# Streaming encoder scan on eight cores: mixing and splitting of the next tile's rows moved to the end of a step, values from the first level on, sample state loaded a step sooner

**Profiler page.** The page is one execution under the profiler, slowest core; times in us unless marked ns, Lnnn a source line. Parts: engine busy times, 40 slices in busy tenths (PEclk is TensorE's granted clock), DMA queues, the critical chain, the costliest instruction groups (busy, mean ns, idle before and its releaser), DMA issues. The chain is left out here.

```text
span 1709.6 us, 45034 instructions; the slowest of 8 cores (1682.7 to 1709.6 us)
## 1 busy us (share of the span) xinstructions
PE 1424.4 (83%) x19020; PEld 1054.7 (62%) x19144; DVE 1079.7 (63%) x1966; ACT 863.2 (50%) x1707; POOL 418.9 (24%) x312
## 2 busy tenths in 40 slices
PE   4999999999559478898999999978874898698787
PEld 3666666665435357776777777767773455476545
DVE  5888888867577466676666767556645442446452
ACT  5777777755453244454555555423443323545433
POOL 1111111101037153334333434134410233000021
PEclk8999999999779789999999999967997999698799
DMA  7254444465862522333322322244245612812241
GB/s 209 101 198 149 149 149 149 146 225 185 261 220 88 143 82 77 88 88 91 89 77 77 97 81 77 77 112 155 90 149 188 223 58 73 232 61 87 91 150 43
DMA packets 132961, 217.28 MB, mean 127 GB/s; under 512 B 53740, under 2 KB 55564, under 8 KB 132760
## 3 DMA queue, kind: packets, MB, share of 16 engines
q1 hardware_dynamic: 132760, 214.39, 39.5%
HBM read 152.48 MB, written 61.88 MB: 125 GB/s over the span
## 5 line engine op out<-in xcount | busy, mean ns | idle before, releaser
L1695 ACT CAST a_tu<-a_pm 128x512 f16<-128x512 f32 (+1 forms) x198 | 115.2, 582 | 238.2 <-PE a_pu L1485 233.8
L1841 DVE TENSOR_TENSOR a_sc<-a_psc,masks 128x512 f32<-128x512 f32 (+1 forms) x136 | 84.4, 662 | 135.4 <-PE a_psc L1451 124.4
L1889 DVE TENSOR_TENSOR a_mp<-a_pm,masks 128x512 f16<-128x512 f32 (+1 forms) x198 | 127.6, 670 | 51.9 <-PE a_pm L1473 51.4
L1783 POOL TENSOR_TENSOR a_sc<-a_sc,masks 128x512 f32<-128x512 f32 (+1 forms) x68 | 98.6, 1449 | 251.3 <-DVE a_sc L1841 251.3
L673 POOL TENSOR_TENSOR a_rn<-a_clip,a_minus_half 128x8 f32<-128x8 f32 x34 | 55.7, 1638 | 389.7 <-DVE a_clip L737 389.7
L835 PE MATMUL a_pk<-a_wk,a_mix_high 128*128 128x512 f32 x256 | 149.3, 583 | 0.0
L1622 PE MATMUL a_pch<-wv,a_mix_high 128*128 128x512 f32 x208 | 123.2, 593 | 23.3 <-POOL a_mix_low L1805 23.3
L1483 PEld LDWEIGHTS a_pm<-a_tu,a_mp 128*128 128x128 f16 (+1 forms) x1584 | 103.3, 100 | 47.9 <-issue 26.4
L1483 PE MATMUL a_pm<-a_tu,a_mp 128*128 128x64 f16 (+1 forms) x1584 | 123.7, 197 | 10.9 <-DVE a_mp L1889 10.8
L1485 PE MATMUL a_pu<-a_mp,a_tu 128*128 128x64 f16 (+1 forms) x1584 | 122.2, 196 | 4.6 <-issue 4.5
L1695 ACT CAST a_tu<-a_pu 128x512 f16<-128x512 f32 (+1 forms) x198 | 116.8, 590 | 0.0
(11 more groups left out here) (442 smaller groups left out, 4203.4 us busy)
## 6 DMA issues: line engine op xcount, KB each, us to landing
factors<-a_stage SPq DMA_DIRECT2D x110, 256.0 KB, 2.4
a_wr<-in_a_w_in SPq DMA_DIRECT2D x8, 2048.0 KB, 10.1
a_xs<-in_x_tiles SPq DMA_DIRECT2D x20, 516.0 KB, 4.4
tok_k<-a_kh SPq DMA_DIRECT2D x34, 256.0 KB, 3.6
tok_b<-a_bh SPq DMA_DIRECT2D x34, 256.0 KB, 3.9
early_fac_a<-factors SPq DMA_DIRECT2D x17, 512.0 KB, 4.1
early_fac_sb<-factors SPq DMA_DIRECT2D x17, 512.0 KB, 4.5
early_fac_k<-factors SPq DMA_DIRECT2D x17, 512.0 KB, 5.5
```

Of the source, the lines that this page charges most:

```text
L1695: last = nc.scalar.copy(half_cols(tu[t % 2][0:w, group[g], i, 0:w], b, i), src)
L1783: nc.gpsimd.tensor_tensor(a, a, m["ident"][0:w, 0:w].unsqueeze(1).to_broadcast([w, 4, w]), ALU.subtract).then_inc(nega_ready, 1)
L1841: nc.vector.tensor_tensor(sc[0:w, 0:2 + t % 2:1 + t % 2, 4 * q + e:4 * q + 4:2, 0:w], psc[e][0:w, :].rearrange("p (i k c) -> p i k c", i=2 ...
L1889: nc.vector.tensor_tensor(half_cols(mp[l][0:w, group[g], 0:w], b, 1), pm[g][0:w, 0:HH * w // 2].rearrange("p (h n c) -> p h n c", h=HH, c= ...
```

**Old kernel.**

| | us |
|---|---|
| time, median of 3 runs | 1712.66 (1706.9 to 1715.77) |
| the profiled execution's own time | 1711.34 |
| its span on the slowest core (core 2) | 1709.6 |
| spans of all eight cores | 1682.7 to 1709.6 |
| TensorE busy | 1424.4 (83%) |
| VectorE busy | 1079.7 (63%) |
| ScalarE busy | 863.2 (50%) |
| GpSimd busy | 418.9 (24%) |
| granted TensorE clock, mean of the span | 0.914 |

**Reference program.**

```python
xprev = jnp.concatenate([shift0[:, None, :], x[:, :-1]], axis=1)
dx = xprev - x
xr, xw, xk, xv, xa, xg = (x + dx * mu[j] for j in range(6))
v = xv @ w_in[2]
...
def step(S, inp):
    r_t, w_t, k_t, v_t, kk_t, a_t = inp
    sa = jnp.einsum('bhvk,bhk->bhv', S, -kk_t)
    S = (S * w_t[:, :, None, :] + sa[..., None] * (kk_t * a_t)[:, :, None, :]
         + v_t[..., None] * k_t[:, :, None, :])
    return S, jnp.einsum('bhvk,bhk->bhv', S, r_t)
```

**Change tried.**

`mix_rows(t + 1)` on VectorE stands between `take_residual(t)` and `take_corrected(t)`, where it stood after level 0 of the tile's own step. ScalarE's two copies (`split_mix`) stand after its copies of the `x` products of the step before, where they stood after its level 0 copies. The first tile's mixing and splitting stand ahead of the loop. The value products are spread from slot 3, where they were spread from slot 5. The state of the sample is loaded in the step before the sample's, where it was loaded in the sample's own step, just ahead of its factors.

```diff
--- before.py
+++ after.py
@@ -1251,7 +1251,7 @@
 
         FILLS = 4
         QUADS = NH // 4
-        SA_SLOT, P_SLOT, V_SLOTS = 1, 3, (5, 23)
+        SA_SLOT, P_SLOT, V_SLOTS = 1, 3, (3, 23)
         FULL_RS, FULL_SA, FULL_O, FULL_P = (0, 8), (8, 10), (12, 16), (17, 20)
 
         SCORE_SLOTS = (3, 7, 11, 15)
@@ -1369,8 +1369,6 @@
                 if t == PRE:
 
                     sp.wait_ge(v_filled, 2 * PRE)
-                    sp.wait_ge(mix_ready, PRE)
-                    sp.dma_start(st_sample, io["state0"]).then_inc(s0_loaded, 16)
 
                 wait(sp, o_filled, nth(t) - 1)
                 for dst, g in ((fac_b, B_), (fac_kr, K_), (fac_r, R_)):
@@ -1391,6 +1389,10 @@
 
                     sp.wait_ge(mix_ready, t + 1)
                     load_x(t + 1)
+                if t == PRE - 1:
+
+                    sp.wait_ge(mix_ready, PRE)
+                    sp.dma_start(st_sample, io["state0"]).then_inc(s0_loaded, 16)
                 if t < TILES:
 
                     wait(sp, p_filled, t)
@@ -1695,6 +1697,14 @@
                         last = nc.scalar.copy(half_cols(tu[t % 2][0:w, group[g], i, 0:w], b, i), src)
                     last.then_inc(tu_taken[g], 1)
 
+            def split_mix(t):
+
+                act.wait_ge(mix_ready, t + 1)
+                wait(act, v_filled, t * 2)
+                nc.scalar.copy(mix_high[:, :, :], mix[:, :, :]).then_inc(high_ready, 1)
+                act.wait_ge(high_ready, t + 1)
+                nc.scalar.copy(mix_rough[:, :, :], mix_high[:, :, :].bitcast(F32)).then_inc(rough_ready, 1)
+
             def take(c, dst, ready, scale=1.0):
                 w = width(c)
                 for i in range(2):
@@ -1729,13 +1739,6 @@
                             act.wait_ge(cor_ready, TILES * 4)
                             cuts.take_high(act, 0)
                     if t < PRE:
-                        if l == 0:
-
-                            act.wait_ge(mix_ready, t + 1)
-                            wait(act, v_filled, t * 2)
-                            nc.scalar.copy(mix_high[:, :, :], mix[:, :, :]).then_inc(high_ready, 1)
-                            act.wait_ge(high_ready, t + 1)
-                            nc.scalar.copy(mix_rough[:, :, :], mix_high[:, :, :].bitcast(F32)).then_inc(rough_ready, 1)
                         if l == 3:
                             take_v(1)
                         if l == 5:
@@ -1759,6 +1762,8 @@
                 if t < TILES:
                     act.wait_ge(x_filled, t + 1)
                     take(t, xs, x_ready)
+                if t + 1 < PRE:
+                    split_mix(t + 1)
                 if c >= PRE:
 
                     act.wait_ge(d_ready, nth(c))
@@ -1769,6 +1774,7 @@
                 nc.scalar.copy(mp[i][:, :, :], m["ident"].unsqueeze(1).to_broadcast([P, NH, P])).then_inc(mp_set, 1)
             for q in range(4):
                 take_na(0, q)
+            split_mix(0)
             for t in range(TILES + 1):
                 step(t)
 
@@ -1949,8 +1955,6 @@
                     decay_factor(c)
 
                 def after(l):
-                    if t < PRE and l == 0:
-                        mix_rows(t)
                     if c == SAMPLE and l == 1:
                         take_few_rs()
                     if c > SAMPLE and l < 2:
@@ -1979,6 +1983,8 @@
                 stages(t, lambda l: take_m(t, l), after)
                 if t < TILES:
                     take_residual(t)
+                    if t + 1 < PRE:
+                        mix_rows(t + 1)
                     take_corrected(t)
                 if c >= PRE:
                     variance(nth(c))
@@ -1997,6 +2003,7 @@
             for q in range(4):
                 first_blocks(0, q)
                 first_turned(0, q)
+            mix_rows(0)
             for t in range(TILES + 1):
                 step(t)
     old.release()
```

**Predicted.** TensorE, busy 456.5 of 505 us in the prompt steps, was taken to set the pace. Terms -23.3 + 5 - 1.5 = -19.8 us, with 3 us for small waits or clock, gave 1696 us, range 1687 to 1708.

**Effect.** New time over old: 1.0077, so slower.

The changed kernel takes 1725.35 us (median of 9 runs) against 1715.77 us for the kernel before in the same comparison (9 runs). The ratio is 1.0077, 95% interval 1.0057 to 1.0097: slower by about 13 us, where 16.7 us faster was forecast. The medians hold a few executions in a slower state (1745.14 and 1818.56 us of the kernel before; 1778.31 us of the changed one, with a granted clock of 0.84 to 0.87 on the cores of one die), and the ratios leave such executions out, so that they are not the quotients of the medians.

What follows compares the result with a forecast made beforehand.

Steps and rivals of the forecast that it cites:

- TensorE's wait of 23.3 us for the low part of the mixed rows: Prompt steps of the scan: TensorE's largest idle piece, 12 waits of 1.94 us a step, would all go, -23.3 us.
- The sample's state, loaded a step sooner: Sample step: TensorE's 7.5 us wait for the state goes, mostly spent again at the last factor load; gain 1.5 us.
- the mixing's place in front of the corrected copies: Prompt steps, VectorE: mixing pushes the first corrected copies from 838.39 to 839.1; charged 0.4 us a step, 5 us.
- eight mixing operations of 2.19 us into a gap of 1.47 us: VectorE behind the residuals, about 836.9 to 839.1: mixing exceeds the gap by 0.72 us, about half charged, 5 us.
- The forecast's own way to slower: Prompt steps: mixing costs its full 2.19 us each, 28 us, with a slightly lower clock about 1720 us; chance of slower 0.05.
- 3 us for small waits and the clock together: Denser stretch: small waits between levels may rise or the clock fall a little, 3 us.

**Why the prediction was wrong.**

**What was right.** The forecast that TensorE's wait of 23.3 us for the low part of the mixed rows would go came true: the wait has gone. The sample's state, loaded a step sooner, was to give 1.5 us, with most of TensorE's 7.5 us of waiting spent again behind the last factor load. TensorE now waits 3.5 us for that load and 1.9 us for the residual copies instead, and the stretch behind the sample's residual fell from 46.1 to 44.2 us. In other kernels with the same edit it took 42.6 to 45.3 us, so the mechanism is borne out, and its close size is in part luck. That the mixing's place in front of the corrected copies costs little by itself, 5 us by the forecast, is borne out too: with the collision taken away, leaving the mixing out altogether saved only 3.1 us over the twelve prompt steps.

**The step that failed.** The forecast put eight mixing operations of 2.19 us into a gap of 1.47 us on VectorE, took those 2.19 us from their old place, and charged 0.4 us a step, 5 us, for what they exceed the gap. In the old place GpSimd was idle. In the new place GpSimd was making the low part of the next tile's matrix, which the trace of the kernel before showed from 834.55 to 839.07 us, right across the gap. Both of the mixing's tensor operands lie in SBUF, and in every prompt step two of the eight operations met a running GpSimd operation and ended only after it: 1.26 us for one of them, where six undisturbed ones took 1.66 us together. The mixing took 4.01 us a step. TensorE's new wait for the corrected copies came to 25.6 us, where 5 us had been charged, and by itself it outweighs the 23.3 us gained.

The forecast's own way to slower, the mixing costing its full 2.19 us in each step, 28 us and about 1720 us in all, comes near the measured wait and time by luck. It meant the mixing's place in the order, and with that place kept and GpSimd out of the way TensorE's wait was 2.4 us.

**The main cause, as measured.** VectorE's mixing was moved onto GpSimd's low part and stood still behind it. With the change kept as it is and one wait added, so that GpSimd starts that work only when the mixing is done, the kernel took 1696.54 us, ratio to the kernel before 0.9883 (0.982 to 0.9947), against 1.0077 without it. With the mixing left out altogether it took 1697.48 us, ratio 0.9881. The twelve prompt steps, in the mean of the eight cores of one execution each, took 462.0 us before, 477.9 us in the changed kernel, 451.2 us with GpSimd's work held, and 448.1 us without the mixing. Nearly the whole price of the mixing at its new place is thus the collision; it is about 33 us by the ratios, whose intervals are wide, and 26.7 us by the twelve steps (477.9 less 451.2). It used up what the change gained, and a second cost, told below, made the kernel slower than before.

The Trainium skill, in "SBUF — State Buffer", section "Who interferes with whom", says that a VectorE instruction with two SBUF inputs contends with a GpSimd instruction that reads SBUF, and that the one which starts second blocks until the first has finished; with at most one SBUF input, outside VectorE's two-port modes, it does not contend. The trace agrees on both counts: 1.26 us for a mixing operation that began 0.05 us after GpSimd's, and 0.68 us for residual copies, which read PSUM, beside the same GpSimd work.

**The clock behind the wait.** The wait was traded nearly one for one (25.6 for 23.3 us), but the granted clock fell behind it more often. In the kernel before, 4 of the slowest core's 12 prompt steps had a mean clock of 0.96, in the changed one 8 had 0.95 or 0.96; with GpSimd held, none. Within such a step the clock is 1.00 while TensorE is idle for most of 2 us, and in the two stretches of 2 us behind that its mean is 0.67 and 0.50, which is the lower of its two levels (1.2 GHz). A step with such a fall took 39.6 us instead of 38.0 before, and 40.4 instead of 39.3 us after. "TensorE: Matmul & The Clock Gate", section "What's actually happening", in the Trainium skill has the clock at half or full rate only, with TensorE's recent activity choosing; the 0.50 and the 1.00 agree. The forecast had kept 3 us for small waits and the clock together. An estimate from the steps of all eight cores: 61 falls at 1.1 us are 8.4 us a core, and 26 at 1.6 us were 5.2 us before, so the clock accounts for some 3 us of the 15.9 us lost in the prompt steps.

**A second cost, not in the forecast.** Spreading 16 value units over 20 slots from slot 3 on leaves slots 12 and 17 empty, and TensorE waits 0.68 and 0.67 us behind them for VectorE's masked copies, in levels 3 and 4, where one such wait a step stood before. With the values from slot 5 again and all else as changed the kernel took 1715.6 us, ratio 1.0017 (0.9987 to 1.0046), against 1.0077: the new spread costs some 10 us. The two costs together are more than the loss. By the twelve steps they are 26.7 and 11.1 us against a loss of 15.9 us, which leaves 21.9 us of gain underneath, where the forecast had 18.3 us for the prompt steps. This estimate takes it that the two add up, which no run tests.

**A cost that was suspected and is small.** The decay factor's small product on VectorE rose from 0.16 to 1.17 us, behind GpSimd's low part of the rows. Moved out of the collision it was back at 0.155 us. A step at full clock then took 38.9 instead of 39.3 us, but the clock fell in more of the steps (71 of 96 instead of 61), and the twelve steps took 477.7 us, as with the product in its place (477.9).

What stays open is why the clock falls behind the same wait of 1.96 us in some steps and not in others, and what the waits would cost without the lower clock: no run kept the one without the other. Nor was an arrangement of the value units without gaps, with GpSimd held, tried.

**What to carry to other kernels.**

A duration is valid only beside the neighbours that it was measured with: before an operation of VectorE with both tensor inputs in SBUF is moved into a gap, look at GpSimd's row in that gap, and if it has work there, let that work start behind VectorE's (here one wait turned a ratio of 1.0077 into 0.9883). A longer time of an operation costs only what it adds to the waits of the engine that sets the pace: the small product's 1.0 us added 0.17 us of waiting in a step. When filler units are spread anew, look for the slots that become empty, since here each exposed a wait that the units had covered.

**What the runs showed of the hardware.**

- A VectorE operation with both tensor inputs in SBUF that takes 0.34 us undisturbed takes 1.26 us when it begins 0.05 us behind a GpSimd operation of 1.16 us; in 96 steps this met two operations a step, 1.23 us or more each. A tiny one, 128x8, takes 1.17 us instead of 0.16 us when it begins within GpSimd's operation of 2.38 us. VectorE's copies with one input in PSUM keep their 0.68 us beside the same GpSimd work.
- TensorE idle for 1.96 us at full clock was followed in some steps by a fall of the clock (in the one shown, 2 us at a mean of 0.67 and 2 us at 0.50), while the same idle time in other steps was not: on the slowest core 8 of 12 steps had such a fall. It made a step 1.1 us longer here and 1.6 us longer in the kernel before.
- A load that TensorE had waited 7.5 us for shortened its stretch by 1.9 us (46.1 to 44.2 us) when it was issued a step sooner, since the next load (3.5 us) and VectorE's copies (1.9 us) were waited for behind it. In the kernel before with this edit alone it was 3.5 us.
